# The opening of a two-block transformer kernel: x normalised and transposed beside the modulation products

**Profiler page.** The page is one execution under the profiler, slowest core; times in us unless marked ns, Lnnn a source line. Parts: engine busy times, 40 slices in busy tenths (PEclk is TensorE's granted clock), DMA queues, the critical chain, the costliest instruction groups (busy, mean ns, idle before and its releaser), DMA issues. The chain is left out here.

```text
span 3230.7 us, 40829 instructions
## 1 busy us (share of the span) xinstructions
PE 2895.0 (90%) x13385; PEld 2293.0 (71%) x13385; DVE 2176.3 (67%) x3046; ACT 1623.2 (50%) x2106; POOL 176.9 (5%) x137
## 2 busy tenths in 40 slices
PE   5758896389999999999999598899999998899998
PEld 4635565378888888888887376578888765588887
DVE  6458643489999999999999655645444465554444
ACT  4343332178888888888887333424222324342232
POOL 1720000200000000000000300000000000000000
PEclk8865558599999999999999699999999999999999
DMA  5628441389999999999999421133222320133222
GB/s 210 227 63 312 165 164 37 120 328 390 384 384 390 391 376 391 390 382 384 391 390 350 169 79 46 48 96 98 98 94 84 124 65 27 57 113 98 87 90 91
DMA packets 292940, 660.91 MB, mean 205 GB/s; under 512 B 21865, under 2 KB 146553, under 8 KB 292818
## 3 DMA queue, kind: packets, MB, share of 16 engines
q1 hardware_dynamic: 275746, 601.43, 50.6%
q0 software_dynamic: 10816, 37.11, 3.1%
q10 hardware_dynamic: 6256, 20.75, 1.6%
HBM read 583.65 MB, written 75.58 MB: 204 GB/s over the span
## 5 line engine op out<-in xcount | busy, mean ns | idle before, releaser
L1336 DVE TENSOR_TENSOR weights_low<-pieces,weights_high 128x1024 fp32r<-128x1024 f32 x768 | 890.3, 1219 | 72.0 <-ACT weights_high L1329 62.9
L1329 ACT ACTIVATE weights_high<-pieces 128x1024 fp32r<-128x1024 f32 x768 | 804.6, 1061 | 201.3 <-PE banks L377 201.1
L375 PE MATMUL banks<-weights_high,xT_high 128*128 128x512 f32 x1024 | 403.1, 394 | 1.3 <-DVE weights_low L1336 1.3
L376 PE MATMUL banks<-weights_low,xT_high 128*128 128x512 f32 x1024 | 399.5, 390 | 0.0
L377 PE MATMUL banks<-weights_high,xT_low 128*128 128x512 f32 x1024 | 399.0, 390 | 0.0
L1951 ACT ACTIVATE weights_high<-pieces 128x1024 fp32r<-128x1024 f32 x192 | 200.7, 1053 | 325.3 <-DMA pieces<-in_w_up 249.9
L1955 DVE TENSOR_TENSOR weights_low<-pieces,weights_high 128x1024 fp32r<-128x1024 f32 x192 | 233.5, 1223 | 127.4 <-ACT weights_high L1951 126.5
L375 PE MATMUL banks<-hT_high,weights_high 128*128 128x512 f32 x704 | 282.1, 401 | 2.8 <-DVE hT_low L2977 2.8
L376 PE MATMUL banks<-hT_low,weights_high 128*128 128x512 f32 x704 | 274.7, 390 | 0.0
L377 PE MATMUL banks<-hT_high,weights_low 128*128 128x512 f32 x704 | 274.7, 390 | 0.0
L375 PEld LDWEIGHTS banks<-weights_high,xT_high 128*128 128x128 f32 x1024 | 192.6, 188 | 52.8 <-issue 13.5
(11 more groups left out here) (435 smaller groups left out, 4669.4 us busy)
## 6 DMA issues: line engine op xcount, KB each, us to landing
pieces<-in_w_mlp SPq DMA_DIRECT2D x768, 512.0 KB, 7.6
expert_out<-mask SPq DMA_DIRECT2D x32, 1536.0 KB, 15.0
pieces<-in_w_up SPq DMA_DIRECT2D x64, 512.0 KB, 3.9
pieces<-in_w_down SPq DMA_DIRECT2D x64, 512.0 KB, 3.4
pieces<-in_w_in SPq DMA_DIRECT2D x56, 512.0 KB, 4.9
pieces<-in_w_ada SPq DMA_DIRECT2D x48, 512.0 KB, 4.4
expert_out<-y ACTq DMA_DIRECT2D x32, 512.0 KB, 7.6
pieces<-in_w_out SPq DMA_DIRECT2D x16, 512.0 KB, 4.4
```

Of the source, the lines that this page charges most:

```text
L375: nc.tensor.matmul(out, a[0], b[0], start=start, stop=False)
L376: nc.tensor.matmul(out, a[0], b[1], start=False, stop=False)
L1329: self.core.nc.scalar.activation(self.hi[:, c % E_PARTS, :], self.raw[:, c % E_RAW, :], ACT.Copy).then_inc(self.high.sem, 1)
L1336: self.core.nc.vector.tensor_tensor(self.lo[:, c % E_PARTS, :], self.raw[:, c % E_RAW, :], self.hi[:, c % E_PARTS, :], ALU.subtract).then_ ...
```

**Old kernel.**

- time before, median of 3: 3239.84 us (3238.73 to 3241.59)
- the profiled execution's own time: 3232.5 us
- its span: 3230.7 us
- TensorE busy: 2895.0 us (90%)
- VectorE busy: 2176.3 us (67%)
- ScalarE busy: 1623.2 us (50%)
- GpSimd busy: 176.9 us (5%)
- mean granted clock of TensorE: 0.916

**Computes.**

```python
cond = jax.nn.silu(c)
mod = cond @ w_ada[l] + b_ada[l]
sh1, sc1, gt1, sh2, sc2, gt2 = [m[:, None, :] for m in jnp.split(mod, 6, axis=-1)]

h = rms_norm(x, g_pre_mix[l]) * (1.0 + sc1) + sh1
proj = h @ w_in[l]
```

**Modification.**

`opening_stage` takes the place of the two load stages, `modulation_stage` and `norm_stage`. Its loads go out together: c first, then 4 pieces of weights, x, and the other pieces. ScalarE squares x after the first 4 splits, GpSimd multiplies x by 1/rms into `xn` (in the space of `proj`), TensorE transposes it after modulation groups 1 and 2, and ScalarE copies it to `xT`. Shift and scale are kept as one row each and turned into columns by matmuls with one column of output. `projection_stage` makes the high part of h from `xT` and the columns on ScalarE, the full h and the low part on VectorE, and takes the first group chunk by chunk (for each k all four t). The pieces have 8 places in the ring (6 before), the late rows have the last 4, 4 late rows are loaded ahead, and the selection's array moves from the ring into `mod`. The diff, cut ("..." marks what is left out):

```diff
+def projection_stage(core, pieces, hT, xT, cols, widths, proj, late, turned):
...
+            @block.gpsimd
+            def _(pool):
+                late.add(pool, LATE_FIRST)
+            @block.sync
+            def _(sp):
+                late.load(sp, 6)
+                for q in range((LATE_FIRST - 6) // 2):
+                    pieces.load_piece(sp, count * PIECES)
+                    late.load(sp, 2)
+                pieces.load_ahead(sp, count * PIECES)
+            @block.scalar
+            def _(act):
+                def high(k):
+                    nc.scalar.activation(hT[0][:, k, :], xT[:, k, :], ACT.Identity, bias=cols[:, k:k + 1], scale=cols[:, KD + k:KD + k + 1]).then_inc(h_high.sem, 1)
+                for q in range(PIECES):
+                    high(2 * q)
+                    high(2 * q + 1)
+                    pieces.split_high(act, first + q)
+                for p in range(first + PIECES, first + count * PIECES):
+                    pieces.split_high(act, p)
+                    late.scale(act, LATE_FIRST // (2 * PIECES))
+                turned.sines(act)
...
+                for n, width in enumerate(widths):
+                    if n == 0:
+                        order = [(k, t) for k in range(KD) for t in range(T)]
+                    else:
+                        order = [(k, t) for t in range(T) for k in range(KD)]
+                    for k, t in order:
...
+                def full(k):
+                    dve.wait_ge(*h_high(k + 1))
+                    nc.vector.tensor_scalar(xT[:, k, :], xT[:, k, :], cols[:, KD + k:KD + k + 1], cols[:, k:k + 1], ALU.mult, ALU.add).then_inc(h_full.sem, 1)
+                def low(k):
+                    dve.wait_ge(*h_full(k + 1))
+                    nc.vector.tensor_tensor(hT[1][:, k, :], xT[:, k, :], hT[0][:, k, :], ALU.subtract).then_inc(h_low.sem, 1)
+                for q in range(PIECES):
+                    full(2 * q)
+                    full(2 * q + 1)
+                    low(2 * q)
+                    pieces.split_low(dve, first + q)
+                    low(2 * q + 1)
...
+def opening_stage(core, pieces, x, xn, xT, cols, silu_c, posi, late, W):
...
             @block.sync
             def _(sp):
+                sp.dma_start(silu_c[:, 0, :], W["c_cols"]).then_inc(c_full.sem, 16)
+                for p in range(PIECES):
+                    pieces.load_piece(sp, count * PIECES)
+                for t in range(T):
+                    sp.dma_start(x[:, t, :], W["x"][0, t * P:(t + 1) * P, :]).then_inc(x_full[t].sem, 16)
                 pieces.load_ahead(sp, count * PIECES)
+                late.load(sp, late.places)
...
             @block.gpsimd
             def _(pool):
                 late.clear()
+                for t in range(T):
+                    pool.wait_ge(*ready(t + 1))
+                    nc.gpsimd.tensor_tensor(xn[:, t, :], x[:, t, :], stats[:, 2 * T + t:2 * T + t + 1].broadcast_to([P, D]), ALU.mult).then_inc(xn_ready.sem, 1)
...
-                for p in range(count * PIECES):
-                    if p == PIECES:
-                        nc.scalar.activation(rows[0][:], b_rows[:], ACT.Copy).then_inc(row_high.sem, 1)
+                for p in range(PIECES):
                     pieces.split_high(act, first + p)
+                act.wait_ge(*rows_full(32))
+                nc.scalar.activation(rows[0][:], b_rows[:], ACT.Copy).then_inc(row_high.sem, 1)
+                square(0)
+                square(1)
+                take_root(0)
+                square(2)
+                take_root(1)
+                square(3)
+                take_root(2)
+                take_root(3)
+                for p in range(PIECES, count * PIECES):
+                    pieces.split_high(act, first + p)
+                    if COPY_FROM <= p < COPY_FROM + 2 * T:
+                        j = p - COPY_FROM
+                        act.wait_ge(*turned(j + 1))
+                        nc.scalar.activation(xT[:, 4 * (j % 2):4 * (j % 2) + 4, (j // 2) * P:(j // 2 + 1) * P], core.psum[:, 4 + j % 4, :].rearrange("p (k n) -> p k n", k=4), ACT.Copy).then_inc(copied.sem, 1)
                 late.first_rows(act, W)
-                act.wait_ge(*loaded(16 * len(loads)))
+                act.wait_ge(*others_full(48))
...
+                for q in range(PIECES):
+                    pieces.split_low(dve, first + q)
+                dve.wait_ge(*row_high(1))
+                nc.vector.tensor_tensor(rows[1][:], b_rows[:], rows[0][:], ALU.subtract).then_inc(row_low.sem, 1)
+                mean(0)
+                mean(1)
+                invert(0)
+                mean(2)
+                invert(1)
+                mean(3)
+                invert(2)
+                invert(3)
...
                 def take(n):
                     dve.wait_ge(*product(n + 1))
-                    nc.vector.tensor_copy(mod[:, n * BANK:(n + 1) * BANK], core.psum[:, n % 8, :]).then_inc(taken.sem, 1)
-                for n in range(count):
+                    half = slice((n % 2) * BANK, (n % 2 + 1) * BANK)
+                    to = row[:, n * BANK:(n + 1) * BANK]
+                    if n < 2:
+                        nc.vector.tensor_copy(to, core.psum[0:1, n, :]).then_inc(taken.sem, 1)
+                    else:
+                        nc.vector.scalar_tensor_tensor(out=to, in0=core.psum[0:1, n, :], scalar=1.0, in1=gain[:, half], op0=ALU.add, op1=ALU.mult).then_inc(taken.sem, 1)
+                def column(n):
+                    dve.wait_ge(*turned_cols(n + 1))
+                    nc.vector.tensor_copy(cols[:, 4 * n:4 * n + 4], core.psum[:, n, 0:4])
+                for n in range(1, count):
                     for q in range(PIECES):
                         pieces.split_low(dve, first + n * PIECES + q)
-                        if n == 1 and q == 0:
-                            dve.wait_ge(*row_high(1))
-                            nc.vector.tensor_tensor(rows[1][:], b_rows[:], rows[0][:], ALU.subtract).then_inc(row_low.sem, 1)
-                        if n and q == 1:
+                        if q == 1:
                             take(n - 1)
+                        if q == 3:
+                            column(n - 1)
                 take(count - 1)
-                dve.wait_ge(*taken(count))
-                dve.wait_ge(*loaded(16 * len(loads)))
-                nc.vector.scalar_tensor_tensor(out=mod[:, D:2 * D], in0=mod[:, D:2 * D], scalar=1.0, in1=gain, op0=ALU.add, op1=ALU.mult)
                 dve.wait_ge(*late.rows_full(64))
                 nc.vector.tensor_scalar(late.sums[2][0:1, :], late.sums[2][0:1, :], 1.0, None, ALU.add)
+                column(count - 1)
...
+                def turn_x(t):
+                    pe.wait_ge(*xn_ready(t + 1))
+                    if t >= 2:
+                        pe.wait_ge(*copied(2 * (t - 1)))
+                    transposes_pe(core, pe, xn[:, t, :], turned, 4 + 2 * (t % 2))
+                def turn_row(n):
+                    pe.wait_ge(*taken(n + 1))
+                    for c in range(4):
+                        last = nc.tensor.matmul(core.psum[:, n, c:c + 1], row[:, n * BANK + c * P:n * BANK + (c + 1) * P], core.ident[0:1, 0:1], start=True, stop=True)
+                    last.then_inc(turned_cols.sem, 1)
...
+                        if n and k == 5:
+                            turn_row(n - 1)
                     if n == 0:
+                        pe.wait_ge(*picked(1))
                         pe.wait_ge(*row_low(1))
                     nc.tensor.matmul(bank, pick[:, n, :], rows[0][:], start=False, stop=False)
                     nc.tensor.matmul(bank, pick[:, n, :], rows[1][:], start=False, stop=True).then_inc(product.sem, 1)
+                    if n == 1:
+                        turn_x(0)
+                        turn_x(1)
+                    elif n == 2:
+                        turn_x(2)
+                        turn_x(3)
+                turn_row(count - 1)
...
-    pieces = Pieces(core, ring[:, 0:6, :], sources)
+    pieces = Pieces(core, ring[:, 0:8, :], sources)
     with ExitStack() as ctx:
         posi = core.sb("pos_i1", [P, T], I32, ctx=ctx)
         silu_c = core.sb("silu_c", [P, 2, KD], ctx=ctx)
-        late = LateModulation(core, W, ring[:, 6:10, :], mod, gate, silu_c)
-        with ExitStack() as inner:
-            b_rows = core.sb("b_ada_rows", [4, BANK], ctx=inner)
-            gain = core.sb("gain", [P, D], ctx=inner)
-            load_stage(core, [(silu_c[:, 0, :], W["c_cols"]), (b_rows[:], W["b_ada"][0, 0:2 * D].rearrange("(n m) -> n m", m=BANK)), (posi[:], W["pos_cols"])], "first_loads", lambda sp: pieces.load_ahead(sp, 0))
-            later = [(x[:, t, :], W["x"][0, t * P:(t + 1) * P, :]) for t in range(T)]
-            later += [(gain[:], W["g_pre_mix"][0].partition_broadcast(P))]
-            modulation_stage(core, pieces, mod, silu_c, b_rows, later, gain[:], late, W)
-        part = [mod[:, n * D:(n + 1) * D] for n in range(5)]
```

(142 more changed lines are left out.)

**Forecast.** In the first 160 us the order of the work, no single full engine, was taken as the bound. The projection would end at 134 us instead of 159, so 3240 - 25 = 3215 us, range 3205 to 3225 us.

**After the run.** Run time went down by 0.63%.

| | before | after |
|---|---|---|
| time, median of 4 runs | 3239.28 us (3235.21 to 3241.59) | 3218.49 us (3214.94 to 3220.07) |
| ratio | | 0.9937, 95% interval 0.9921 to 0.9953 |
| span of the profiled execution | 3230.7 us | 3213.2 us |
| first matmul of the projection starts | 71.19 us | 58.13 us |
| last copy of the projection ends | 158.86 us | 143.80 us |

The kernel is 20.8 us faster by the medians, and the interval of the ratio leaves out 1. The page after, the same slices of about 80 us: the large differences are in the first six, and a few digits behind them move by one, since the stages lie 15 us earlier.

What follows compares the result with a forecast made beforehand.

Steps and rivals of the forecast that it cites:

- The x half moves under the modulation products.: Opening: the norm stage goes; its x work runs under the modulation products, shift and scale being applied inside the projection.
- The opening ends near 51 us.: Opening: starts about 6 us sooner, takes in 7.65 us of transposes, about 2 us of small ones, waits and slower splits.
- Scaling begins near 62 us.: After the opening: ScalarE has 8 parts of h and 5 splits, about 10 us, before scaling later modulation rows.
- 17 x 2.68 = 46 us, plus 4; last split near 112 us.: Projection: the 21st row is scaled after 17 GpSimd additions of 2.68 us, plus about 4 us for load and scaling.
- The last copy 22 us after the last split.: Projection's end: it follows the last weight split by 22 us, at 134 us instead of 159.
- All 25 us lie on the path; what follows is unchanged work.: Whole kernel: the projection's 25 us come off the total in full, 3240 - 25 = 3215 us.
- The opening ends near 70 us, 3248 us: Rival in the opening: GpSimd's multiplications and transpose waits delay splits and products, the chain starts later; slower had chance 0.02.

**Why the prediction was right in its sum, and where its steps missed.**

The forecast was 3215 us (3205 to 3225), 25 us faster; measured were 3218.49 us and 20.8 us (15 to 26 by the interval). Its direction and size held. About 15 us of this can be followed to the change.

**Main cause of the outcome.** The projection's first matmul comes 13.1 us earlier. Of this, 7.3 us are the earlier start, and 5.8 us come from a shorter way from the first modulation product to the projection. The stretches, in us, of the kernel before, of the changed one, and of the changed one with the x part moved behind the products:

| | before | after | x behind |
|---|---|---|---|
| first product starts at | 17.83 | 10.57 | 10.52 |
| first product to the copy of the last | 27.42 | 42.00 | 31.25 |
| from there to the first matmul of the projection | 25.94 | 5.56 | 16.65 |
| first matmul of the projection at | 71.19 | 58.13 | 58.42 |

The 25.9 us before consisted of 8.6 us up to the first pass that makes h (the rest of shift and scale, four squares, the root), 14.7 us for eight passes of VectorE, the transposes and the low part, and 2.7 us for the first split:

```profile
47.39 1.06 ACT L300 ACTIVATE junk<-x 128x1024 f32<-128x1024 f32 x1 [9.74 <-PEq L739]
...
53.84 1.28 DVE L315 SCALAR_TENSOR_TENSOR h<-x,stats,mod 128x1024 f32<-128x1024 f32 x1
...
56.44 1.97 PE L277 MATMUL banks<-ident,h 128*128 128x128 f32 x8 [11.91 <-DVE h L318]
...
63.67 4.87 DVE L322 TENSOR_TENSOR hT_low<-banks,hT_high 128x512 fp32r<-128x512 f32 x8
...
71.19 0.80 PE L375 MATMUL banks<-weights_high,hT_high 128*128 128x512 f32 x1 [5.64 <-DVE weights_low L225]
```

With the x part behind the products, but made the new way, the first two of these took 0.6 and 9.3 us: two squares ran while products still did, and two beside GpSimd, and one pass of GpSimd per tile, the transposes and the copies are left, while shift, scale and the low part are made chunk by chunk in the projection. Against this stand 3.8 us more for the products and 2.8 us between the last copy to xT and the first part of h, mostly spent on a small row that was loaded late. How the 5.8 us divide among these parts is read from the timelines; no run undid them one by one.

The start was tried alone, in part: with the two load stages put back in front, the first product started 3.9 us later, the last copy came 5.4 us later, and the kernel took 3225.26 us.

The lead reaches the end only by two companions of the change: with 6 places for the pieces instead of 8 it shrank to 2.1 us at the last copy and the kernel took 3234.05 us; with the projection's first group taken tile by tile it shrank to 8.7 us (3228.11 us). The 8 places in the kernel before, alone, gave nothing (ratio 1.0003). With all of it the last copy is 15.1 us earlier, and the stages after the mixer start 14.7 us earlier.

**"The x half moves under the modulation products."** The forecast counted costs of this placement but took for granted that it helps. At the marks (the first part of h, the last copy, the sums after the mixer) it does not. With the GpSimd multiplications, the transposes and half of the squares behind the products, h began at 54.44 us instead of 54.15, the last copy came 0.4 us later, and the kernel took 3221.89 us. A gain of up to 3.4 us by the medians is not excluded, but it is not seen in the stages that the change touches. In the changed kernel the head start is spent by 31.7 us, the end of the second of the four groups of products. ScalarE squares x between splits 4 and 5, so that split 5 comes at 18.43 us instead of 15.79 (with x behind, 3.83 us of that stretch were a wait for a load), and the second group starts 2.70 us late. Beside GpSimd two splits of VectorE take 4.26 us instead of 2.35, and the granted clock was 0.75 in this group against 1.00 with x behind; the group ends at 31.73 us, where it ended at 26.04 us with x behind. How much of that is the splits and how much the clock stays open. The windows of this group, after and with x behind (us, busy by engine, granted clock, DMA share, GB/s):

```profile
18.28:31.73 13.45, 10.75 (x36) 7.26 (x36) 9.80 (x10) 4.94 (x6) 7.23 (x3) 0.75 0.93 342
```

```profile
18.44:26.04 7.60, 7.60 (x35) 5.53 (x35) 6.02 (x7) 6.29 (x6) 0.00 (x0) 1.00 1.05 408
```

The third and fourth group then take 10.1 us each, with 16 transposes before each and ScalarE alternating splits with copies, against 7.5 us with x behind and 6.3 us before.

**"The opening ends near 51 us."** It ended at 53.87 us, though the start came 7.3 us sooner and not 6. The transposes were over-priced: 7.65 us were counted for 32, from a stretch in which eight took 1.97 us at a granted clock of 0.54; in the changed kernel 16 took 1.97 us at 1.00. The small matmuls that turn shift and scale into columns were put at 2 us; with x behind, each group that holds some of them took 7.5 us where it took 6.3 before, 3.7 us over three groups. The waits and the slower splits were under-priced too.

**"Scaling begins near 62 us."** 64.55 us, most of it the late end of the opening: ScalarE's 8 parts and 5 splits took 10.4 us (10 were forecast).

**"17 x 2.68 = 46 us, plus 4; last split near 112 us."** This term, the chain of later modulation rows (ScalarE scales one, GpSimd adds it, its place is loaded again) up to the last weight split, is the one that was mis-sized. The chain did pace the end: with the 24 late rows left out the kernel took 3200.2 us and the last copy came at 124.87 us. But from the first scaling to the last split it took 56.8 us, not 50. The first addition took 5.98 us, beside VectorE making low parts back to back, where the first three took 8.10 us together before, with VectorE mostly idle; the others took (68.26 - 5.98)/23 = 2.71 us each, as forecast; and a load from issue to landing (median 4.6 us) with the scaling, 5.8 us, stands where 4 were counted, beside 1.2 us for the first scaling. That adds up to 56.3 us.

**"The last copy 22 us after the last split."** 22.5 us.

**"All 25 us lie on the path; what follows is unchanged work."** The marks gave 15.1 us at the last copy, 10 less than forecast. The total came nearer because the untouched stages happened to take less time: 2.4 us less in the profiled pair (from the sums after the mixer, 5.8 us more up to the second block, 8.2 less in it). Against a later and larger set of runs of before (14, median 3235.84 us) the gain is 17.4 us. No run shows a cause of this part in the change, and it stays open; the sum was partly lucky.

**"The opening ends near 70 us, 3248 us", the way to the other side.** This did not come.

**What to carry to other kernels.**

Moving work from a gap in TensorE's time "under" another stage gains only if the engines that feed that stage have room: compare the groups' periods with and without it, since here, at the marks, the products paid back all that the overlap hid. The gain came from an earlier start and from a shorter way of x to the projection. And a lead at the start of a stage must be carried through its queue: look for what the in-order engine and the in-order load queue wait for next (here the return of the first split place, then the pieces behind late rows), because either alone can take the lead back.

**What the runs showed of the hardware.**

GpSimd and VectorE slow each other more unevenly than a mean shows. Four multiplications of GpSimd on 128x1024 floats took 9.41 us beside VectorE's splits and 7.44 us with VectorE nearly idle; an addition has a median of 2.41 us, and the one that began at 65.76 us, while VectorE ran passes back to back, took 5.98 us. VectorE's splits beside the multiplications took 2.13 us on average instead of 1.2. VectorE's timeline of the changed kernel, beside GpSimd's multiplications (16.10 to 25.51 us), after them, and beside that addition:

```profile
19.50 4.26 DVE L226 TENSOR_TENSOR weights_low<-pieces,weights_high 128x1024 fp32r<-128x1024 f32 x2 [0.78 <-ACT weights_high L220]
...
29.58 1.23 DVE L226 TENSOR_TENSOR weights_low<-pieces,weights_high 128x1024 fp32r<-128x1024 f32 x1
...
65.92 0.69 DVE L475 TENSOR_TENSOR hT_low<-xT,hT_high 128x512 fp32r<-128x512 f32 x1
66.52 1.22 DVE L226 TENSOR_TENSOR weights_low<-pieces,weights_high 128x1024 fp32r<-128x1024 f32 x1
67.66 0.68 DVE L475 TENSOR_TENSOR hT_low<-xT,hT_high 128x512 fp32r<-128x512 f32 x1
68.26 1.22 DVE L226 TENSOR_TENSOR weights_low<-pieces,weights_high 128x1024 fp32r<-128x1024 f32 x1
```

The Trainium skill, page "SBUF — State Buffer", section "Who interferes with whom", calls the contention for the port pair that VectorE and GpSimd share an exclusive lock, and says that a VectorE instruction with two inputs in SBUF contends with a GpSimd instruction that reads SBUF. The trace agrees: VectorE's four passes with two inputs kept their undisturbed lengths, and the addition ended at 71.74 us, 2.3 us after the last of them, which is about the length of a whole addition.

The granted clock was lower where TensorE had gaps. In the kernel before, after 11.9 us without a matmul, it was 0.54 over the 32 transposes (56.4 to 66 us). Its mean over the projection (of the levels 1.2 and 2.4 GHz, 0.5 and 1 in the profile) was 0.88 with the late rows, with TensorE busy 69.76 of 87 us, and 0.96 without them, with 65.23 of 67 us, for the same 288 matmuls.
